# Fifteen projection jobs of each token mixer as three rounded products, with casts on ScalarE and subtractions on GpSimd

**Profiler page.** How to read it: one execution, slowest core, us unless ns; L and a number is a source line. 1 busy time by engine, 2 the same in 40 slices (tenths; PEclk the granted TensorE clock), 3 DMA queues, 4 the chain that set the end, 5 groups by cost and what they waited for, 6 DMA issues and landing times.

```text
span 2705.8 us, 45006 instructions
## 1 busy us (share of the span) xinstructions
PE 2589.5 (96%) x18834; PEld 1886.1 (70%) x18834; DVE 1404.1 (52%) x2831; ACT 785.9 (29%) x1496; POOL 0.2 (0%) x4
## 2 busy tenths in 40 slices
PE   7999989999999988999999999999999999999998
PEld 7999878999999877999777643333358884333333
DVE  7874864786784674764233404433354632344323
ACT  4341444344332353432233211111033331111110
POOL 0000000000000000000000000000000000000000
PEclk8999989999999998999999999999999999999999
DMA  9877311675776420554221399999982248999998
GB/s 367 311 279 272 141 49 63 264 297 203 293 295 226 169 78 3 218 218 187 89 83 63 138 417 427 427 428 426 428 351 97 76 171 335 427 428 427 428 427 345
DMA packets 72642, 701.53 MB, mean 259 GB/s; under 512 B 8816, under 2 KB 11504, under 8 KB 11760
## 3 DMA queue, kind: packets, MB, share of 16 engines
q1 hardware_dynamic: 72432, 698.54, 64.2%
HBM read 697.46 MB, written 1.05 MB: 258 GB/s over the span
## 4 chain that ended last, share of the span: by engine, by line
PE 81%; DMA 10%; DVE 4%; ACT 2%; issue 1%; SPq 0%; DVEq 0%; ACTq 0%
PE ps L1462 13%; DMA ring<-slabs 10%; PE ps L925 10%; PE ps L1694 9%; PE ps L1693 9%; PE ps L1695 9%; PE ps L1487 6%; PE ps L916 4%; PE ps L1502 3%; PE ps L1179 2%; PE ps L1257 2%; PE ps L1672 1%; PE ps L907 1%; PE ps L1700 1%; PE ps L892 1%
## 5 line engine op out<-in xcount | busy, mean ns | idle before, releaser
L1694 PE MATMUL ps<-arena_parts 128*128 128x256 f32 x2032 | 572.0, 282 | 0.0
L1693 PE MATMUL ps<-arena_parts 128*128 128x256 f32 x2032 | 569.5, 280 | 0.0
L1695 PE MATMUL ps<-arena_parts,ring_parts 128*128 128x256 f32 x2032 | 569.0, 280 | 0.0
L1695 PEld LDWEIGHTS ps<-arena_parts,ring_parts 128*128 128x128 f32 x2032 | 385.7, 190 | 0.0
L1693 PEld LDWEIGHTS ps<-arena_parts 128*128 128x128 f32 x2032 | 382.8, 188 | 0.2
L1694 PEld LDWEIGHTS ps<-arena_parts 128*128 128x128 f32 x2032 | 381.8, 188 | 0.2
L3451 DVE TENSOR_TENSOR ring_parts<-ring,arena_parts 128x2048 fp32r<-128x2048 f32 x140 | 319.3, 2291 | 113.0 <-ACT arena_parts L1890 112.7
L1890 ACT CAST arena_parts<-ring 128x2048 fp32r<-128x2048 f32 x140 | 265.8, 1907 | 301.2 <-DMA ring<-slabs 293.9
L925 PE MATMUL ps<-h,ring 128*128 128x256 f32 (+1 forms) x1152 | 270.6, 391 | 2.0 <-DVE h L3443 1.8
L1462 PE MATMUL ps<-ring,arena 128*64 128x512 f32 x1088 | 248.8, 600 | 20.4 <-DMA ring<-slabs 13.8
L3275 DVE TENSOR_TENSOR x<-ps,x 128x544 f32<-128x544 f32 x256 | 173.7, 720 | 164.3 <-PE ps L1502 111.6
(11 more groups left out here) (426 smaller groups left out, 2903.0 us busy)
## 6 DMA issues: line engine op xcount, KB each, us to landing
ring<-slabs SPq DMA_DIRECT2D x278, 1024.0 KB, 5.4
ring<-slabs SPq DMA_DIRECT2D x128, 2048.0 KB, 17.3
more<-slabs SPq DMA_DIRECT2D x60, 2048.0 KB, 17.2
more<-slabs SPq DMA_DIRECT2D x4, 1024.0 KB, 24.5
arena<-aside SPq DMA_DIRECT2D x2, 1024.0 KB, 13.9
h<-aside SPq DMA_DIRECT2D x2, 1024.0 KB, 8.0
x<-xT SPq DMA_DIRECT2D x1, 1024.0 KB, 6.6
outT<-x SPq DMA_DIRECT2D x4, 256.0 KB, 2.6
```

The costliest lines, as they stand in the source:

```text
L1693: nc.tensor.matmul(out, w_hi, v_hi, start=start, stop=False, skip_group_check=True)
L1694: nc.tensor.matmul(out, w_hi, v_lo, start=False, stop=False, skip_group_check=True)
L1695: return nc.tensor.matmul(out, w_lo, v_hi, start=False, stop=stop, skip_group_check=True)
```

**Old kernel.**

| | before |
|---|---|
| median of 3 runs, us | 2702.93 (2698.22 to 2704.76) |
| span of the profiled execution, us | 2705.8 |
| PE busy | 2589.5 us, 96% |
| PEld busy | 70% |
| DVE busy | 1404.1 us, 52% |
| ACT busy | 785.9 us, 29% |
| POOL busy | 0.2 us |
| chain that ended last | PE 81%, DMA 10%, DVE 4%, ACT 2%, issue 1% |
| ACT cast 128x2048 float32 to float32r (FFN) | 1907 ns |
| one slab of 1024 KB into the ring, from issue to landing | 5.4 us median |
| the same, 12 slabs issued from 236 to 272 us | 6.8 us median |

**Computes.**

```python
def token_mix(h, w_in, conv_w, a_log, ..., w_out, cos, sin):
    (qkv, z, b_raw, a_raw, q_n, kc, vc, ks, vs, kw, vw, g_raw) = split_cols(h @ w_in, IN_SIZES)
    y_gdn = gated_deltanet(qkv, z, b_raw, a_raw, conv_w, a_log, dt_bias, gdn_norm_g)
    y_nsa = native_sparse_attention(q_n, kc, vc, ks, vs, kw, vw, g_raw, cos, sin,
                                    pe_k, w1_k, w2_k, pe_v, w1_v, w2_v, nsa_norm_g)
    return jnp.concatenate([y_gdn, y_nsa.astype(y_gdn.dtype)], axis=-1) @ w_out
```

**Modification.** Fifteen jobs of each mixer (twelve qkv, three of four z) take `thirds` with 24 float32r matmuls in place of eight float32 ones. ScalarE rounds h once (two halves) and each job's half slab (128 x 1024) into one of three buffers in the arena; GpSimd subtracts to get the low parts, those of the weights in place in the ring. Casts 0, 1 and 2 stand in ScalarE's program behind its reads of jobs 3, 4 and 5; cast 3 behind the first exponentials; the others, one in each of units 2 to 13, behind those of the unit. Casts 0 and 1 read the slab at place 14 of the first mixer's plan, cast 2 that at place 15.

```diff
--- before.py
+++ after.py
@@ -166,6 +166,10 @@
                 out += ups(e + 1, 0) + ups(e + 1, 1) if 1 <= e < NE - 1 else []
                 out += [("edown", st[1], e, h, "pe") for h in range(2 if e else 0)]
     return out
+
+
+MIX_SPLIT = (14, 15, 16, 17, 23, 24, 26, 27, 29, 30, 31, 32, 35, 38, 39)
+MIX_CASTS = {2: (4,), 3: (5,), 4: (6,), 5: (7,), 6: (8,), 7: (9,), 8: (10,), 9: (11,), 10: (12,), 12: (13,), 13: (14,)}
 
 
 def nth_slab(st, slab, n):
@@ -503,7 +507,7 @@
         ring, ring_parts = twice("ring", [P, RING, SLAB])
         x = sb("x", [P, KC, T2])
         h = sb("h", [P, KC, T2])
-        more = sb("more", [P, 4, SLAB])
+        more, more_parts = twice("more", [P, 4, SLAB])
         wide = more[:, 2:4, :].rearrange("p n w -> p (n w)")
         sq = wide[:, 0:KC * T2].rearrange("p (k n) -> p k n", k=KC)
         hid = wide[:, KC * T2:(KC + 4) * T2].rearrange("p (a b n) -> p a b n", a=2, b=2)
@@ -536,6 +540,7 @@
 
         s = {n: sem(n) for n in (
             "consts", "tables_in", "x_in", "meta_in", "pos_in", "cond_ready", "cond_rows", "cond_wide", "table_ready", "act_chain", "dve_chain",
+            "mix_h_hi", "mix_h_lo", "mix_w_hi", "mix_w_lo",
             "sq_ready", "ss_ready", "rstd_ready", "h_mul", "h_ready", "ada_sum", "w_hi", "w_lo",
             "h_hi", "h_lo", "hq_hi", "hq_lo",
             "up_done", "silu_done", "hid_done", "y_done", "y_added", "aside_in", "proj_done", "proj_act",
@@ -808,6 +813,17 @@
             return [i for i in split_slabs if slab_at[q] <= i < slab_at[q + 1]] if st[0] in ("ffn", "hg") else []
 
         hq_hi, hq_lo = part(HQ_H, KC, T2), part(HQ_H + KC * T2, KC, T2)
+        mix_h = more_parts[:, 0:2, :].rearrange("p a (k n) -> p a k n", k=KC)
+
+        def mix_hi(m):
+
+            return part(KBE + 1024 * (m % 3), KC, P)
+
+        def mix_half(q, m, whole):
+
+            _, _, sl, c0, _ = stage_jobs(stages[q])[MIX_SPLIT[m]]
+            i = nth_slab(stages[q], slab_at[q], sl)
+            return i, whole[:, place[i], :].rearrange("p (k n) -> p k n", k=KC)[:, :, c0:c0 + P]
 
         def norm_of(st):
 
@@ -915,6 +931,13 @@
                         for k in range(KC):
                             mm = nc.tensor.matmul(ps[0:size, b, 0:width], rhs[:, k, at:at + size],
                                                   wt[:, k, c0:c0 + width], start=(k == 0), stop=(k == KC - 1))
+                    elif st[0] == "mix" and i in MIX_SPLIT:
+                        m = MIX_SPLIT.index(i)
+                        pe.wait_ge(s["mix_h_lo"], 2 * st[1] + 2)
+                        pe.wait_ge(s["mix_w_lo"], len(MIX_SPLIT) * st[1] + m + 1)
+                        hi, (_, lo) = mix_hi(m), mix_half(q, m, ring_parts)
+                        for k in range(KC):
+                            mm = thirds(bank(b, n), hi[:, k], lo[:, k], mix_h[:, 0, k], mix_h[:, 1, k], k == 0, k == KC - 1)
                     else:
                         ks = range(KC)
                         if kind == "out" and st[0] in ("mix", "fox"):
@@ -1915,6 +1938,14 @@
                     mark(nc.scalar.activation(sq[:, 4 * g:4 * g + 4, 0:T1], qo[:, 4 * g:4 * g + 4], ACT.Square), q, "sq", g)
                 nc.scalar.preload_act_table_set("natural_log_exp_and_others")
 
+            def mix_cast(q, m):
+
+                i, half = mix_half(q, m, ring)
+                slab_here(act, i)
+                if m >= 3:
+                    act.wait_ge(s["proj_done"], job_at[q] + MIX_SPLIT[m - 3] + 1)
+                nc.scalar.copy(mix_hi(m), half).then_inc(s["mix_w_hi"], 1)
+
             def mix_task(q, st, i):
 
                 kind, idx, _, _, _ = stage_jobs(st)[i]
@@ -2475,8 +2506,13 @@
                                "nk": lambda: nqk[:, 4 + idx], "vc": lambda: view(VC, T1)}[kind]()
                         nc.scalar.copy(dst, bank((job + i) % 4, T1)).then_inc(s["proj_act"], 1)
 
+                    for e in range(2):
+                        act.wait_ge(s["h_ready"], KC * st[1] + 4 * e + 4)
+                        nc.scalar.copy(mix_h[:, 0, 4 * e:4 * e + 4], h[:, 4 * e:4 * e + 4, 0:T1]).then_inc(s["mix_h_hi"], 1)
                     for i in range(14):
                         evict(i)
+                        if i in (3, 4, 5):
+                            mix_cast(q, i - 3)
                     gba_read = job_read[proj_end(q) - 1]
                     act.wait_ge(s[gba_read[0]], gba_read[1])
                     mark(nc.scalar.activation(view(SMALL + 128, 2, 28), view(SMALL, 2, 32)[:, :, 0:28], ACT.Exp,
@@ -2485,6 +2521,7 @@
                     mix_task(q, st, 14)
                     mix_task(q, st, 15)
                     exp(0)
+                    mix_cast(q, 3)
                     gdn_gates(q, st[1])
                     nsa_blocks(q, st[1], job)
                     for n_unit in range(24):
@@ -2493,6 +2530,8 @@
                         copy(n_unit)
                         if n_unit + 1 < 24:
                             exp(n_unit + 1)
+                        for m in MIX_CASTS.get(n_unit, ()):
+                            mix_cast(q, m)
                         if n_unit in (6, 7):
                             gdn_decays(q, n_unit - 6)
                         if n_unit == 11:
@@ -2536,6 +2575,21 @@
                 elif st[0] == "moe":
                     moe_act(q, st[1])
 
+
+        @block.gpsimd
+        def _(pool):
+            for q, st in enumerate(stages):
+                if st[0] != "mix":
+                    continue
+                for e in range(2):
+                    four = slice(4 * e, 4 * e + 4)
+                    pool.wait_ge(s["mix_h_hi"], 2 * st[1] + e + 1)
+                    nc.gpsimd.tensor_tensor(mix_h[:, 1, four], h[:, four, 0:T1], mix_h[:, 0, four].bitcast(F32), ALU.subtract)\
+                        .then_inc(s["mix_h_lo"], 1)
+                for m in range(len(MIX_SPLIT)):
+                    pool.wait_ge(s["mix_w_hi"], len(MIX_SPLIT) * st[1] + m + 1)
+                    nc.gpsimd.tensor_tensor(mix_half(q, m, ring_parts)[1], mix_half(q, m, ring)[1], mix_hi(m).bitcast(F32),
+                                            ALU.subtract).then_inc(s["mix_w_lo"], 1)
 
         @block.vector
         def _(dve):
```

**Forecast.** The prediction took TensorE to set the pace through most of a mixer's attention units. 10 us saved over both mixers and 6.5 us lost to the first mixer's slab wait gave -3.5 us, 2699.4 us, range 2690 to 2709.

**Effect.** The kernel now needs 1.2% more time.

| | before | after |
|---|---|---|
| median of 4 runs, us | 2703.85 (2698.22 to 2711.22) | 2736.26 (2735.61 to 2737.03) |
| ratio of after to before | | 1.0118, 95% interval 1.0103 to 1.0133 |
| profiled execution: span, us | 2705.8 | 2735.2 |

The kernel became 32 us slower by the medians; the two profiled executions lie 29.4 us apart. These are the totals of its page: busy us by engine, and the chain of waits by engine.

A forecast was written before the change was run, and what follows sets the result against it.

The forecast's parts named there:

- I keep 5 us per mixer: Attention units: shorter projection jobs in TensorE's chain give 7.1 us per mixer, of which 5 are kept, 10 in all.
- small unworked allowance for VectorE: Attention units: faster units meet VectorE, about 79% busy from 310 to 330 us; part of the cut from 7.1 to 5.
- The saving on TensorE: Projection jobs: 24 matmuls take 2.80 us instead of 3.51, 0.71 us less per job, for ten jobs in the chain.
- the strongest way to the other side: Attention units: GpSimd's subtractions and ScalarE's casts slow VectorE's chain; only 2 us per mixer kept, 2705.4 us with the slab wait.
- The cast ahead of the keys: Attention units: one cast stands ahead of ScalarE's work for the keys, in the chain, and costs about 1 us.
- The wait for slabs in the first mixer: First mixer's start: early casts wait for slabs 14 and 15, so job 10 and VectorE's chain come 6.5 us late.
- the forecast of no delay: Second mixer's start: fewer ada slabs stand ahead, so its slabs come in time.

**Why the prediction was wrong.**

The forecast was 2699.4 us, 3.5 us faster, with a range of 2690 to 2709: 5 us saved in each mixer's attention units, and 6.5 us lost in the first mixer in a wait for a weight slab. Measured were 2736.3 us, 32 us slower.

**Main cause, from the traces: GpSimd's subtractions hold up VectorE, which then sets the pace of the attention units.** The unit stretch, from the first scores on TensorE to ScalarE's table load ahead of its work for the keys, went from 62.7 to 74.7 us in both mixers, 24 us together. In the first mixer's stretch VectorE runs the same instructions with 17.3 us more busy time, beside ten subtractions of 2.35 to 2.6 us; in the second it is the same 17.3 us. Nine of the ten lengthened exactly one VectorE instruction each, by nearly the same amount whatever its own length: six of the thirty convolution taps with both inputs in SBUF (0.485 to 2.5 us), one of two 128x32 products of two SBUF inputs (0.19 to 2.1 us), one 128x8 scalar-tensor-tensor of two SBUF inputs (0.17 to 1.97 us) and one of thirteen 128x2 tensor-scalar instructions from SBUF to SBUF (0.17 to 2.22 us). That is 12.1 + 1.9 + 1.8 + 2.0 = 17.8 us by the rows of the instructions, whose times overlap a little, so it covers the 17.3 us. The chain of waits of the stretch changed hands with it: TensorE had 41.9 of its 62.7 us before and none after, when VectorE has 44.8 us, "issue" (most of it the held instructions) 23.2 and ScalarE 6.7. The tenth subtraction ran beside VectorE instructions that read PSUM, and these kept their 0.34 us. This agrees with the Trainium skill, page "SBUF — State Buffer", section "Who interferes with whom": a VectorE instruction with two SBUF inputs contends with a GpSimd instruction that reads SBUF, and one with at most one SBUF input outside the two-port modes does not. It was not tested by a run with smaller subtractions.

Two other causes can be weighed from the same traces. ScalarE's casts: one of 0.94 us, behind the first exponentials, lies in the chain of the stretch, and the others do not, so they are at most a small part of the 12 us. TensorE's clock: the mean granted clock of the stretch fell from 1.00 to 0.91, but TensorE is not in its chain any more, so the lower clock did not set its length.

**"I keep 5 us per mixer": this step failed.** The 5 us were what the prediction kept of 7.1 us, ten shorter TensorE jobs of 0.71 us, after a microsecond for a cast and a small unworked allowance for VectorE, which it called about 79% busy from 310 to 330 us. It had no term for what GpSimd's subtractions do to VectorE in its main sum. In the same trace VectorE was already 94% busy from 290 to 310 us (18.84 of 20 us), and over the whole unit stretch it had 11.0 us of idle time, less than the 17.3 us that were added. Measured is +12.0 us per mixer up to the keys; counted over each whole mixer it is +10.7 us in the first, with the slab wait taken off, and +8.1 in the second, in place of -5 in each.

The saving on TensorE was priced rightly: away from the low clock the 24 matmuls of a job start within 2.8 to 2.9 us, where a float32 job took 3.51 us. It is off the path: with VectorE busy 92% of the stretch (69.03 of 74.73 us), TensorE idles 10.5 us, and two of its jobs, at a lower granted clock, took 4.7 and 5.1 us in the first mixer. Outside the stretch some of it seems to be kept, though no run separates it: counted from the start of the second mixer the first scores come 1.06 us earlier (51.49 in place of 52.55 us), and from the table load ahead of the keys to the end of the mixer it is 105.53 us before and 102.68 after. The prediction did name GpSimd slowing VectorE as the strongest way to the other side, but let it cost 3 us a mixer; the two mixers came out 15.7 and 13.1 us above their -5.

**The cast ahead of the keys: wrong reading.** The prediction took off about 1 us for a cast ahead of ScalarE's work for the keys, and the description of the change puts a cast in each of units 2 to 13. Neither holds: casts 4 to 14 stand in units 2 to 10, 12 and 13, and unit 11, which does the keys, has none. From the table load ahead of that work to the one behind it, it is 5.2 us in both traces.

**The wait for slabs in the first mixer: mechanism right, size off.** The step was that the first cast, which needs slab 14, stands in ScalarE's program ahead of a read that frees a PSUM bank, that job 8 waits for this bank, and that slab 15 is only issued behind job 8. Forecast were slab 14 at 255.9 us, job 8 done at 259.1, slab 15 at 264.5 and job 10 late by 6.5 us. Measured were the casts at 256.1 and 266.1 us and job 10 late by 9.1 us. Of the 2.6 us missing, 2.0 are job 8 itself: priced at 1.8 us, it took 3.79 us at a granted clock of 0.50, the lower level of 1.2 GHz, after TensorE had stood still for 4.2 us. Most of the rest is that the mixer began 0.95 us earlier in this trace while slab 14 came no sooner. All of the 9.1 us was on the path, as VectorE's first rotary-embedding instruction behind it began 9.2 us later too (277.52 after, 269.26 before, and 0.95 for the earlier start). In the second mixer ScalarE did wait 4.4 us for the slab of its first cast, but TensorE's jobs kept their times: there the forecast of no delay came true.

The sum as measured: the first mixer +9.2 us ahead of the units, +12.0 in them and -1.3 behind them; the second -1.1, +12.0 and -2.85; +1.4 from the stages outside the mixers, unexplained. With the mixers' terms rounded, that is the 29.4 us between the two spans: the two unit stretches bring 24.0 us of it and the slab wait 9.2, and what is saved elsewhere is small.

**What to carry to other kernels.**

Work given to an idle GpSimd is priced by what VectorE does in the same microseconds, not by GpSimd's own slack: list VectorE's instructions with two SBUF inputs there, and for each GpSimd instruction that meets one of them add most of the GpSimd instruction's length (here about 2.0 of 2.4 us), once. Where VectorE has less idle time than this adds up to, the stage becomes VectorE's. Before a cast or a copy is put in an engine's program ahead of a read that frees a PSUM bank, ask when its DMA is issued, as one late slab held the whole job list. And a long stretch of one engine at 100% says what a faster engine is worth only as far as the next engine's idle time, here 11 us of 62.7.

**What the runs showed of the hardware that was not expected.**

- A GpSimd subtraction of 128x1024 float32 with both inputs in SBUF took 2.35 to 2.61 us for the weights, and a VectorE instruction with two SBUF inputs that met one was lengthened by most of that: 0.17 to 1.97 us and 0.485 to 2.5 us. Beside the subtractions of the activations, 3.06 to 3.35 us each, 1.28 us became 3.37. The added 1.8 to 2.1 us hardly depend on the instruction's own length, so it was blocked, not slowed in proportion.
- The profile shows no releaser for this: the line is longer and the chain says "issue". The sign is a maximum far above the median in a group whose minimum and median did not move (483/485/2511 ns).
- A 128x2 VectorE instruction of 0.17 us from SBUF to SBUF with one input took 2.22 us at 312.26 us, beside a subtraction from 312.07 us on. The Trainium skill, page "SBUF — State Buffer", section "Who interferes with whom", says that tensor_scalar can enter a two-port mode and can then contend with GpSimd; this instruction agrees.
- After standing still for 4.2 us in a wait for a PSUM bank TensorE ran the next 3.5 us at a granted clock of 0.50, and a job of 1.95 us took 3.79 us. In the unit stretch, with its idle time, the mean granted clock was 0.91 in place of 1.00.
